# Four merge rows moved into the last head, and the first norm, the heads and the branch-B additions reordered

### Which function is being tuned?

```python
u = rmsnorm(x, norm_mix)
xr, gr, xm, zm, pi, pf, ga, gb = split(u @ w_in)
xr_c = causal_conv(xr);  h_seq = rglru(xr_c)          # scan over time
y_a = h_seq * gelu(gr)
xm_c = silu(causal_conv(xm))
q, k = xm_c @ wq, xm_c @ wk;  v = xm @ wv              # 8 heads
h_m = mlstm_chunkwise(q, k, v, pi, log_sigmoid(pf))    # chunked matrix memory
y_b = sigmoid(zm) * h_m
mix = sigmoid(ga) * (y_a @ wpa) + sigmoid(gb) * (y_b @ wpb)
x = x + mix @ w_out
x = x + relu(rmsnorm(x, norm_mlp) @ w_up)**2 @ w_down
y = rmsnorm(x, norm_final)                             # and the states
```

### Which lines change?

In the first pair of products, GR blocks are multiplied between XR blocks, the weight chunks come in the order that this asks for, and the norm's matmuls stand after the last XR block. In each head the first score and its transposed keys are multiplied ahead of the sixth value chunk, the PSUM banks of the transposes are swapped, and ScalarE scales the first keys ahead of the value copies. Six instead of five branch-B rows are added before the end of the next head's convolution, each from the fourth on one step earlier. In the last head the first four merge rows run between the additions of branch B; their gates and branch-A rows get buffers of their own (`vt`, `tmp`), and the merged rows go to the operand's blocks in the order 4..7, 0..3. Rows 4 to 7 follow the gates one by one.

```diff
+def act_row(n):
+    return (n + KB // 2) % KB
...
+    gates = [tmp[:, 1 + n % 2, :] for n in range(KB)]
+    for n in EARLY:
+        gates[n] = vt[:, (n - 2) * COLS:(n - 1) * COLS]
+    mixa = [tmp[:, (3, 0)[n % 2], :] for n in range(KB)]
...
@@ @block.sync @@
+        sp.dma_start(w_raw[:, 0, :], w_d[0]).then_inc(s_raw[0], 16)
         sp.dma_start(small[:], small_d).then_inc(s_small, 16)
         for j in range(KB):
             sp.dma_start(acc[:, j, :], x_t[j]).then_inc(s_x[j], 16)
-            if j < 2:
-                sp.dma_start(w_raw[:, j, :], w_d[j]).then_inc(s_raw[j], 16)
+            if j == 0:
+                sp.dma_start(w_raw[:, 1, :], w_d[2]).then_inc(s_raw[1], 16)
...
@@ @block.gpsimd @@
         split(0, 0, True)
         split(1, 0, True)
+        split(0, 1, False)
+        pool.wait_ge(s_ssum, KB - 1)
+        split(1, 1, False)
...
@@ @block.tensor @@
+        def first_xr(k):
+            pe.wait_ge(s_nlo, k + 1)
+            weight_block(RG_SLOT[0][XR], k, KB - 1, (0, 2)[k // 4] if k % 4 == 0 else None, 0, (k % 4) * P, k % 4 == 3,
+                         *U)
+        def first_gr(k):
+            weight_block(RG_SLOT[0][GR], k, KB - 1, (1, 3)[k // 4] if k % 4 == 0 else None, 1, (k % 4) * P, k % 4 == 3,
+                         *U)
+        def first_pair():
+            pe.wait_ge(*rg_free(XR, 0, 0))
+            pe.wait_ge(*rg_free(GR, 0, 0))
+            first_xr(0)
+            first_xr(1)
+            first_gr(0)
+            first_xr(2)
+            first_gr(1)
+            first_xr(3)
+            first_gr(2)
+            first_gr(3)
+            for k in range(4, KB):
+                first_xr(k)
+            first_norm()
+            first_gr(4)
+            first_gr(5)
+            for t in range(TILES):
+                broadcast(t)
+            first_gr(6)
+            first_gr(7)
...
@@ @block.tensor, head @@
+            def scores(c):
+                if c == 0:
+                    pe.wait_ge(w_colz, 1)
+                    pe.wait_ge(s_drB, b0 + 1)
+                elif c == 1:
+                    pe.wait_ge(s_drA, a0 + 2)
...
+                nc.tensor.transpose(ps[:, 5 - 3 * (c % 2), 0:P], kz[:, k0:k0 + CH],
+                                    small[:, S_ID:S_ID + P]).then_inc(m_s_mm, 1)
             for c in range(NCH):
-                if c == 6:
-                    pe.wait_ge(s_drB, b0 + 1)
+                if c == 5:
+                    scores(0)
...
-            scores(0)
             scores(1)
...
@@ @block.scalar, head @@
+            keys(0)
             act.wait_ge(s_va, h + 1)
...
             nc.scalar.activation(vt3[:, 6:NCH, 0:DV], half_v(3, NCH - 6), ACT.Copy).then_inc(s_drB, 1)
-            keys(0)
             keys(1)
...
+            if last:
+                for n in range(2):
+                    load(mixa_d, n, mixa[n], g_in[n])
+                    load(gb_d, n, gates[EARLY[n]], g_gb[n])
...
@@ @block.scalar, merge @@
+        for n in range(4):
+            gate_on(n)
+        for n in range(4):
+            mix_hi(n)
+        for n in range(4, KB):
+            gate_on(n)
+            mix_hi(n)
...
@@ @block.vector, xm @@
+                other(3)
                 dve.wait_ge(m_xhi, 2 * h + cb + 1)
                 tt(xm_lo[:, cb, :], preq[:, TAIL:], xm_hi[:, cb, :].bitcast(F32), ALU.subtract, m_xlo)
-                other(3)
+                other(4)
                 dve.wait_ge(m_sig, 2 * h + cb + 1)
                 tt(conv1, conv1, conv2, ALU.mult, m_silu)
...
-                other(4)
+                other(5)
                 dve.wait_ge(m_chi, 2 * h + cb + 1)
...
@@ @block.vector, head @@
-                for half in range(2):
-                    dve.wait_ge(s_chunk, c0 + 6 + 2 * half + 2)
-                    rest(slots[half], tmp[:, GATE_ROW[half], :], s_dr[half])
+                dve.wait_ge(s_chunk, c0 + 8)
+                rest(slot_a, gates[0], s_drA)
+                for n in EARLY:
+                    dve.wait_ge(g_gb[n - 2], 16)
+                    tt(gates[n], gates[n], rstd[:], ALU.mult, g_u)
+                dve.wait_ge(s_chunk, c0 + 10)
+                rest(slot_b, gates[1], s_drB)
+                done = KB
+                add(0)
+                gate_times_b(0)
+                add(1)
+                plus_a(0)
+                add(2)
+                gate_times_b(1)
+                add(3)
+                mix_lo(0)
+                add(4)
+                plus_a(1)
+                add(5)
+                gate_times_b(2)
+                add(6)
+                mix_lo(1)
+                add(7)
...
+        plus_a(2)
+        gate_times_b(3)
+        plus_a(3)
+        dve.wait_ge(m_cout, 32 * HEADS + 16)
+        mix_lo(2)
+        mix_lo(3)
...
+        for n in range(4, KB):
+            gate_out(n)
+            gate_times_b(n)
+            plus_a(n)
+            mix_lo(n)
```

More of the change, by code:

```diff
@@ L198 @@
 EARLY = (2, 3)
-GATE_ROW = (1, 2, 3, 3, 1, 2, 1, 2)
-MIXA_ROW = (3, 0, 0, 0, 0, 3, 0, 3)
-MIXA_AFTER = ((), (2,), (3,), (4,), (6,), (7,), (), ())
+def act_row(n):
+    return (n + KB // 2) % KB
 GELU_C = 0.044715
@@ L533, in rg_pair @@
                 at = [5 * n + q for q in range(4)] + [4 * n + D_AO, 4 * n + (D_AO + 1)] + [5 * n + 4]
+                if isinstance(i, int) and n == 0:
+                    at[1], at[2] = at[2], at[1]
                 for q in range(7):
@@ L678, in _ @@
         split(1, 0, True)
+        split(0, 1, False)
+        pool.wait_ge(s_ssum, KB - 1)
+        split(1, 1, False)
         def both(i):
-            split(0, i + 1, False)
-            split(1, i + 1, False)
-        loop(pool, W_MLP // 2 - 1, both)
+            split(0, i + 2, False)
+            split(1, i + 2, False)
+        loop(pool, W_MLP // 2 - 2, both)
         def lo(group, r, product, src):
@@ L782, in _, with weight_block @@
     def _(pe):
+        def weight_block(slot, k, last_k, chunk, ws, off, last, rhs_hi, rhs_lo, before=None, done=None):
+            if chunk is not None:
+                pe.wait_ge(s_wlo, chunk + 1)
+            if before is not None:
+                before(k)
+            hi, lo = w_hi[:, ws, off:off + P], w_lo[:, ws, off:off + P]
+            for n, (w, r) in enumerate(((hi, rhs_hi), (hi, rhs_lo), (lo, rhs_hi))):
+                for t in range(TILES):
+                    mm = nc.tensor.matmul(slots[slot][:, t, :], w, r(k)[:, t * TW:(t + 1) * TW],
+                                          start=(k == 0 and n == 0), stop=(k == last_k and n == 2))
+            if last:
+                mm.then_inc(s_chunk, 1)
+            elif k == last_k and done is not None:
+                mm.then_inc(done, 1)
         def product(slot, blocks, rhs_hi, rhs_lo, before=None, done=None):
-            last_k = len(blocks) - 1
             for k, (chunk, ws, off, last) in enumerate(blocks):
[L787 to L800, removed]
+                weight_block(slot, k, len(blocks) - 1, chunk, ws, off, last, rhs_hi, rhs_lo, before, done)
         def full(chunk):
@@ L836, in rg @@
                 at = RG_SLOT[half]
-                pe.wait_ge(*rg_free(XR, i, half))
-                product(at[XR], pick(c), *U, before=(lambda k: pe.wait_ge(s_nlo, k + 1)) if start else None)
-                pe.wait_ge(*rg_free(GR, i, half))
                 if start:
-                    first_norm()
-                product(at[GR], pick(c + 2), *U,
-                        before=(lambda k: [broadcast(t) for t in range(TILES)] if k == 1 else None) if start else None)
+                    first_pair()
+                else:
+                    pe.wait_ge(*rg_free(XR, i, half))
+                    product(at[XR], pick(c), *U)
+                    pe.wait_ge(*rg_free(GR, i, half))
+                    product(at[GR], pick(c + 2), *U)
                 pe.wait_ge(*rg_free(GA, i, half))
@@ L906, in head @@
             pe.wait_ge(s_drA, a0 + 1)
+            def scores(c):
[4 more added lines that the diff above has]
+                    pe.wait_ge(s_drA, a0 + 2)
+                k0, t0, n = KEY0[c], COL0[c], CLEN[c]
+                nc.tensor.matmul(ps[:, 6 + c % 2, 0:n], kz[:, k0:k0 + CH], preq[:, t0:t0 + n], start=True, stop=True)
+                nc.tensor.transpose(ps[:, 5 - 3 * (c % 2), 0:P], kz[:, k0:k0 + CH],
+                                    small[:, S_ID:S_ID + P]).then_inc(m_s_mm, 1)
             for c in range(NCH):
-                if c == 6:
-                    pe.wait_ge(s_drB, b0 + 1)
+                if c == 5:
+                    scores(0)
                 out = ps[:, c // 2, (c % 2) * DV:(c % 2 + 1) * DV]
@@ L997, in _ @@
         loop(pe, KB // 2 - 2, gb)
-        A = (lambda k: act_hi[:, k, :], lambda k: act_lo[:, k, :])
+        A = (lambda k: act_hi[:, act_row(k), :], lambda k: act_lo[:, act_row(k), :])
         def wo(i):
@@ L1337, in _, with load @@
         flat = ps[:].rearrange("p a b -> p (a b)")
+        def load(dram, n, dst, inc):
```

(49 more changed lines are left out.)

### Where does the old version spend its time?

The page is one execution under the profiler, slowest core; times in us unless marked ns, Lnnn a source line. Parts: engine busy times, 40 slices in busy tenths (PEclk is TensorE's granted clock), DMA queues, the critical chain, the costliest instruction groups (busy, mean ns, idle before and its releaser), DMA issues.

```text
span 2235.4 us, 37437 instructions
## 1 busy us (share of the span) xinstructions
PE 2158.3 (97%) x14230; PEld 2127.3 (95%) x14230; DVE 1450.4 (65%) x1516; ACT 707.3 (32%) x932; POOL 1130.2 (51%) x783
## 2 busy tenths in 40 slices
PE   7999999999999999999999998988999999999898
PEld 6999999999999999999999998988999998999888
DVE  6576767165757676676657547467978644456986
ACT  4443434123223232323232202134444332323322
POOL 4556565342424333342434243456777776678860
PEclk9999999999999999999999999999999999999999
DMA  3211213421212112121212123422555554626422
GB/s 124 68 58 61 63 57 103 145 91 47 75 53 59 55 48 65 43 65 47 65 43 75 38 83 116 145 88 94 199 176 177 200 193 177 249 87 240 163 63 81
DMA packets 91873, 227.73 MB, mean 102 GB/s; under 512 B 9072, under 2 KB 14320, under 8 KB 86928
## 3 DMA queue, kind: packets, MB, share of 16 engines
q1 hardware_dynamic: 55856, 104.53, 15.4%
q10 hardware_dynamic: 35936, 122.07, 15.2%
HBM read 167.13 MB, written 59.44 MB: 101 GB/s over the span
## 4 chain that ended last, share of the span: by engine, by line
PE 78%; DVE 10%; issue 5%; ACT 3%; DMA 3%; POOL 1%; DVEq 0%; ACTq 0%; SPq 0%; POOLq 0%
PE ps L795 43%; PE ps L1019 23%; PE ps L1122 4%; DVE vt L1790 2%; PE ps L916 2%; DMA form_lo<-hid_forms 2%; DVE acc L1793 2%; PE ps L944 1%; DVE tmp L1793 1%; PE ps L962 1%; PE ps L965 1%; ACT vt L1132 1%; DVE xm_lo L1793 1%; PE ps L970 1%; DVE act_lo L1793 1%
## 5 line engine op out<-in xcount | busy, mean ns | idle before, releaser
L672 POOL TENSOR_TENSOR w_hi<-w_raw,ones 128x512 fp32r<-128x512 f32 x218 | 265.9, 1220 | 834.9 <-PE ps L795 806.6
L795 PE MATMUL ps<-u_hi,w_hi 128*128 128x364 f32 x1560 | 348.1, 331 | 17.0 <-POOL w_lo L675 9.8
L675 POOL TENSOR_TENSOR w_lo<-w_raw,w_hi 128x512 fp32r<-128x512 f32 x218 | 348.4, 1598 | 17.1
L795 PE MATMUL ps<-u_hi,w_lo 128*128 128x364 f32 x1560 | 344.8, 329 | 0.0
L795 PE MATMUL ps<-u_lo,w_hi 128*128 128x364 f32 x1560 | 344.3, 329 | 0.0
L795 PEld LDWEIGHTS ps<-u_hi,w_hi 128*128 128x128 f32 x1560 | 271.1, 189 | 19.5 <-issue 10.8
L795 PEld LDWEIGHTS ps<-u_lo,w_hi 128*128 128x128 f32 x1560 | 271.8, 188 | 0.0
L795 PEld LDWEIGHTS ps<-u_hi,w_lo 128*128 128x128 f32 x1560 | 271.6, 188 | 0.0
L1019 PE MATMUL ps<-form_hi,hi 128*128 128x274 f32 x784 | 166.0, 293 | 12.2 <-DVE form_lo L1793 6.0
L1019 PE MATMUL ps<-form_hi,w_hi 128*128 128x274 f32 x776 | 165.3, 295 | 6.2 <-POOL w_lo L689 3.1
L1019 PE MATMUL ps<-form_hi,lo 128*128 128x274 f32 x784 | 165.2, 292 | 0.0
(11 more groups left out here) (293 smaller groups left out, 4465.5 us busy)
## 6 DMA issues: line engine op xcount, KB each, us to landing
w_raw<-in_w SPq DMA_DIRECT2D x290, 256.0 KB, 2.6
form_lo<-hid_forms ACTq DMA_DIRECT2D x21, 1096.0 KB, 9.9
rstd<-in_w SPq DMA_DIRECT2D x42, 256.0 KB, 2.7
hid_forms<-acc ACTq DMA_DIRECT2D x12, 822.0 KB, 6.3
form_hi<-hid_forms ACTq DMA_DIRECT2D x9, 1096.0 KB, 7.3
bc<-out_rows ACTq DMA_DIRECT2D x8, 1092.0 KB, 6.1
hid_forms<-stage ACTq DMA_DIRECT2D x6, 1096.0 KB, 4.5
hid_forms<-acc ACTq DMA_DIRECT2D x12, 548.0 KB, 7.4
```

The lines of the kernel that those rows point to most:

```text
L672: nc.gpsimd.tensor_tensor(w_hi[:, c, :], w_raw[:, c, :], one, ALU.mult).then_inc(s_whi, 1)
L675: nc.gpsimd.tensor_tensor(w_lo[:, c, :], w_raw[:, c, :], w_hi[:, c, :].bitcast(F32), ALU.subtract).then_inc(s_wlo, 1)
L795: mm = nc.tensor.matmul(slots[slot][:, t, :], w, r(k)[:, t * TW:(t + 1) * TW], start=(k == 0 and n == 0), stop=(k == last_k and n == 2))
```

### How long did it take before?

| | before |
|---|---|
| median of 3 runs | 2237.89 us (2234.7 to 2239.44) |
| the profiled execution's own time, its span | 2237.2 us, 2235.4 us |
| TensorE matmul busy | 2158.3 us (97%) |
| TensorE weight load busy | 2127.3 us (95%) |
| VectorE busy | 1450.4 us (65%) |
| GpSimd busy | 1130.2 us (51%) |
| ScalarE busy | 707.3 us (32%) |
| granted TensorE clock, mean | 0.989 |

### What was expected?

TensorE, busy in 97% of the span, was taken to set the time; 6 + 3.5 + 3 + 7 + 3 = 22.5 us off its path gave 2215.5 us, forecast as 2216 us, between 2207 and 2230.

### What happened to the run time?

Change in run time: -1.1%.

| | before | after |
|---|---|---|
| median | 2238.27 us (4 runs, 2234.7 to 2239.44) | 2211.64 us (4 runs, 2210.01 to 2215.0) |
| the profiled execution's own time, its span | 2237.2 us, 2235.4 us | 2210.01 us, 2208.2 us |
| TensorE matmul busy | 2158.3 us (97%) | 2150.4 us (97%) |
| VectorE busy | 1450.4 us | 1462.3 us |
| granted TensorE clock, mean | 0.989 | 0.991 |

The ratio is 0.9894, with a 95% interval of 0.9881 to 0.9906: 26.6 us faster, inside the range that was forecast.

The account below looks back on a forecast made before the run.

Parts of the forecast that it names:

- Merge rows: Last head: four merges in VectorE's idle gaps between branch B's additions remove the output product's wait, 7 us, plus 3 us clock.
- the clock: Output product: granted clock averages 0.74 over 20 us after the wait, 5 us lost, of which 3 us were counted back.
- Branch B: Products wait 7.6 us for VectorE's additions; one addition more before the next head's low halves returns about 3 us.
- Start: First pair: GR blocks among XR blocks fill 6.0 us of low-half waits; two new one-us waits paid for elsewhere; worth 6 us.
- Keys: Each head: first score and keys ahead of value copies; 3.5 us back of 4.0 us waited over eight heads.
- The other side: Merge steps stretch to 2.2 us or wait for DMA, delaying branch B's additions; early splits stall first pair; about 2245 us; slower 0.03.

### Why the total came out as forecast, and which steps did not

The forecast was 2216 us between 2207 and 2230; 2211.64 us was measured. The direction and the places were right: the gains lie in stages that TensorE bounds, and they were kept to the end. Of the 26.6 us, 10.8 us were won in the last four gates and the output product, where VectorE now finishes the merge rows in time, 7.8 us in branch B, 3.55 us at the start and 2.2 us at the keys. The single terms were not all right, and in the largest the mechanism was wrong.

**Merge rows (forecast 10 us, measured 10.8 us).** The prediction held that the rows had to go into VectorE's idle gaps between branch B's additions, one step to a gap, so that four rows were over when the last gates began. That step failed twice. Four rows are twelve VectorE steps and there are seven gaps; the last of the twelve ended at 1316.09 us, 9.6 us after the gates began, and TensorE still did not wait. And the gaps are not the cause: with the same steps moved behind the last addition the kernel took 2210.43 us, and the gates with the output product 144.60 us instead of 144.07 us. The size came out because it was read from what TensorE lost, which comes back by whatever way VectorE gets done in time. Of the clock the prediction read 5 us from a mean that also covers idle time, and counted 3; the output product's matmuls took 99.32 us before and 96.04 us after, 3.3 us. What the 10.8 us consist of, by the length of these two stages:

| kernel | gates + output product | step |
|---|---|---|
| before | 154.83 us | |
| rows and loads after the last head, row by row, but with buffers of their own | 149.82 us | 5.0 us |
| and the loads, scaled gates and first sigmoids early | 149.57 us | 0.25 us |
| and VectorE's steps in the new order, all behind the last addition | 144.60 us | 5.0 us |
| and in the gaps (the change) | 144.07 us | 0.5 us |

There are two main causes of 5 us each. One is the order of VectorE's steps after the last addition. With the old order and everything early the kernel took 2218.79 us. VectorE drained a gate ahead of rows that were already waiting: it idled 2.40 and 2.35 us for TensorE at two gates, and two rows instead of one stood behind the last gate, so that the last row was ready at 1369.06 us instead of 1362.55 us with the new order behind the last addition. The last block of the first output row waited 3.7 us, and the clock was lower behind the wait. In the new order the first four rows go as a batch and each later gate is followed by its own row; which of these two counts more was not tried. The early loads bring nothing under the old order, but the new order was run only with them, so there they may be needed. The other 5 us came with the remaining differences from the kernel before, among them that gates and branch-A rows no longer share a scratch row; with all rows after the last head and row by row, but with buffers of their own, the kernel took 2217.89 us. The traces show where that kernel gains. Up to the drain of the second of the last gates both run alike: it begins 24.93 us after the end of the last addition in either. The drain of the third begins 45.88 us after it before and 40.34 us with the own buffers. Between these drains VectorE has two waits that are not in the kernel with its own buffers: 2.64 us for an early gate's load that was issued only when its scratch row came free, and 1.56 us for a sigmoid that ScalarE could not begin earlier, because it first waited for the low part that frees the same row for another load:

```profile
1351.96 2.09 DVE L1793 TENSOR_TENSOR tmp<-tmp,rstd 128x1092 f32<-128x1092 f32 x1 [2.64 <-DMA tmp<-early_gb]
...
1363.05 1.30 DVE L1793 TENSOR_TENSOR tmp<-tmp,acc 128x1092 f32<-128x1092 f32 x1 [1.56 <-ACT tmp L1132]
```

```profile
1361.90 1.12 ACT L1132 ACTIVATE tmp<-tmp 128x1092 f32<-128x1092 f32 x1 [2.89 <-DVE act_lo L1793]
```

The two are 4.2 us of the 5.5 us; no run changed the buffers alone, so that these make all of the 5 us is argued, not shown.

**Branch B (forecast 3 us, measured 7.8 us).** The step that was mis-sized: one addition more ahead of the next head's low halves was expected to take back about 3 of 7.6 us of waiting for additions. Of the 7.6 us, 1.8 us are a wait outside the heads, and the rest, 0.84 us in each of seven heads, goes entirely, because in each head it was one and the same wait: the fourth addition stood behind the 2.1 us low part of `xm`, and TensorE stood 0.84 us before the slot that it had to free. Moved ahead of it, no wait is left, and each head gains 1.11 us, 0.27 us more than the visible wait. With the additions alone put back the kernel took 2218.73 us, and around the wait TensorE's groups of three matmuls start 1.50 and 0.61 us apart instead of 0.50 us each, which is the 1.11 us.

**Start (forecast 6 us, measured 3.55 us, 4.1 us as an average of the six traces with the new start).** The idle gaps between the first blocks were filled as forecast, by GR blocks multiplied between XR blocks. With the first loads, splits and products alone put back the kernel took 2215.76 us. Two things were taken too lightly. The first weight chunk, loaded earlier, was to bring TensorE's start forward and did not: the first row's load now stands behind it, TensorE waits for that row's low part, and it began at 10.17 us instead of 9.77 us. And the second XR chunk can be split only after the fourth XR block; the split took 2.74 + 2.19 us while VectorE worked (1.04 + 1.28 us for the next chunk, with VectorE idle), so that one wait of 2.31 us came where two of about one each were expected. The forecast had no term for the clock behind such a wait. It was lower for a while (0.84 over the next stretch), as these windows of the changed kernel show: the first from TensorE's start to the wait, the second from there to the norm.

```profile
10.17:23.66 13.49, 13.49 (x70) 13.49 (x70) 13.20 (x11) 13.24 (x14) 3.08 (x2) 1.00 0.52 210
23.66:34.23 10.57, 8.26 (x41) 7.99 (x41) 6.45 (x4) 2.08 (x2) 5.07 (x4) 0.84 0.12 32
```

From TensorE's own start to the first gate product of the RG branch (`rglru`) the stretch took 50.14 us before. With the new start it took 46.19 to 46.21 us in three traces, in which the clock fell behind the wait, and 44.65 or 44.66 us in three, in which it did not.

**Keys (forecast 3.5 us, measured 2.2 us).** The wait of 0.50 us for the first keys went, but 0.23 us of waiting for the value copies came in its place in each head, since ScalarE now makes the keys first. The forecast left 0.5 us of the 4.0 us for what comes in its place; it was 1.8 us. With the first score and its keys alone put back the kernel took 2215.71 us (2211.97 to 2218.03), too wide for so small a term; values and chunks took 23.45 us in a head again, against 23.17 us with the change.

**The other side.** The strongest way to a slower kernel was that merge steps stretch beside GpSimd and make branch B's additions late. They did stretch, to 2.4 us, but the last head's branch B did not get longer for it: 23.85 us before and after, with no wait of TensorE in it. The early split did stall the first pair, by the 2.31 us above, and the start was won all the same.

The four measured terms, 10.8 + 7.8 + 3.55 + 2.2 = 24.3 us, stand against 26.6 us between the medians. The rest is within the scatter of the stages that the change does not touch: the MLP alone took 635.27 to 641.11 us in the traces with the new code. Two terms too small and two too large nearly cancelled. That is luck, and a total inside the range says little about its parts.

### What carries over to other kernels?

Before moving work into an engine's idle gaps, look at what stands behind the last event that the next stage needs: here it brought 5.0 us to order VectorE's steps so that none waits for a late input while ready ones stand behind it, and filling the gaps brought 0.5 us. A wait that recurs once in every loop round may have one cause, and moving the single step that makes it then returns all rounds at once, as the 7.8 us of branch B did. When a wait is taken away, add up what else releases the same instruction, since the next release time is what the gain is measured against.

### What did the runs show of the hardware?

Short waits cost TensorE's clock in some executions and not in others. After about the same wait in the first pair of products (2.31 and 2.24 us), the stretch from TensorE's start to the RG branch's first gate product took 46.19 us in one trace and 44.66 us in another; behind the wait in the changed kernel each three matmuls of 364 columns take 0.9 us instead of 0.5 us for a time, the lower of the two levels (1.2 GHz), as the starts in TensorE's timeline show:

```profile
26.63 0.74 PE L805 MATMUL ps<-u_hi,w_hi 128*128 128x364 f32 x3 [2.31 <-POOL w_lo L685]
27.21 0.67 PE L805 MATMUL ps<-u_lo,w_hi 128*128 128x364 f32 x3
27.71 0.79 PE L805 MATMUL ps<-u_hi,w_lo 128*128 128x364 f32 x3
28.30 1.11 PE L805 MATMUL ps<-u_hi,w_hi 128*128 128x364 f32 x3
29.20 1.11 PE L805 MATMUL ps<-u_lo,w_hi 128*128 128x364 f32 x3
```

After a wait of 2.6 us ahead of the first head, k and q took about 7.6 us in seven of eight traces (before, the change and six variants) and 6.08 us in the eighth. The Trainium skill, page "TensorE: Matmul & The Clock Gate", Part 1, says that the default state is throttled, that activity releases it, and that the number of slow matmuls differs from run to run. These traces agree with the last: the clock fell in some of them and not in others. So one trace of such a stretch is not enough to price it to 1.5 us.

A VectorE step with both inputs in SBUF took 1.28 to 1.30 us alone and often 2.1 to 2.4 us beside a GpSimd split, while the additions, with one input in PSUM, kept 1.28 to 1.30 us. The changed kernel's timelines show both: GpSimd's split at 1301.90 us, and VectorE's steps beside and after it.

```profile
1301.90 1.30 POOL L685 TENSOR_TENSOR w_lo<-w_raw,w_hi 128x512 fp32r<-128x512 f32 x1
```

The VectorE step `vt<-vt,acc` at 1301.94 us took 2.40 us, the addition after it 1.28 us. The Trainium skill, page "SBUF — State Buffer", section "SBUF: two separate sides", says that a VectorE operation with two SBUF inputs and a GpSimd operation that reads SBUF shut each other out for a whole instruction; the 1.1 us of stretch agree with a step that started just after the 1.30 us split.
